# TensorE opens a quarter of the weights on its high part and waits for the low part where it reads it

## The chip, the cores and the metric

The kernel runs on one core of a Trainium2 chip. The metric is the device time of one execution in microseconds; of several executions the median is taken. All engines of the core (TensorE, VectorE, ScalarE, GpSimd, SyncE) run their own instruction streams and meet only at semaphores.

## The reference

Two blocks of a language model run one after the other on 256 tokens of width 1024, in fp32: two layers that mix three kinds of attention with a gated feed-forward, then one layer with block attention, a state-space scan and 16 routed experts. For this change the matrix products with weights matter:

```python
def hybrid_layer(x, ...):                 # twice
    h = rms_norm(x, norm1_g)
    z = h @ w_in                          # 17 slices feed three mixers
    ...
    y = (sigmoid(g_m) * (hm @ p_m) + sigmoid(g_a) * (ha @ p_a) + sigmoid(g_r) * (hr @ p_r))
    x = x + y @ w_out
    h2 = rms_norm(x, norm2_g)
    return x + (silu(h2 @ w_gate) * (h2 @ w_up)) @ w_down      # D_FF = 2816

def second_block(x, ...):
    proj = rms_norm(x, mix_norm_g) @ w_in
    ...
    x = x + (gate_a * y_a + gate_b * y_b) @ w_out
    x = x + hier_moe(rms_norm(x, ffn_norm_g), ...)             # 16 experts, 2 a token, D_FF 512
    x = x + sigmoid(x @ w_ple_gate) * (p @ w_ple_proj)
    return rms_norm(x, final_norm_g)
```

## The kernel before

All weights come from memory as a stream of *quarters*: 256 rows by 512 columns of fp32 (QK = 2 blocks of 128 rows, QC = 512 columns), 512 KB each. To multiply them nearly as exactly as fp32, but in the faster fp32r format, each quarter is split in two: the high part is the weight rounded to fp32r, the low part is what the rounding lost. The activations are split the same way. A product then has three terms: high weight by high activation, high weight by low activation, low weight by high activation.

A quarter passes through four engines. SyncE loads it into one of RING = 3 slots of `raw` (for experts, into a longer ring in `arena`). ScalarE copies it to the fp32r tile `w_hi` (function `high`, L1402) and counts `s_hi`; it first waits for the load and for `s_used`, which says that TensorE is done with the quarter three earlier. GpSimd subtracts `w_hi` from `raw` into `w_lo` (L1835, in four pieces of 256 columns, for the first 354 quarters; L1842, in one piece, for the 78 after that) and counts `s_lo`. TensorE multiplies, and counts `s_used` with the last matmul of the quarter. The next load into a slot of `raw` waits for `s_hi` and `s_lo` of the quarter that was there.

On TensorE, the function `quarter` waits for `s_lo`, which can only come after `s_hi`, and hands out both tiles. In `product` (matmuls at L671) a quarter is 12 matmuls: for each of TT = 2 tiles of 128 tokens, for each of the 2 row blocks, the three terms in turn. Each matmul loads 128 x 128 activations as its stationary operand and streams 512 columns of weights. A product over 1024 rows has four quarters, one over 512 rows two; the two token tiles gather in two banks, and ScalarE or VectorE read the first while the second is still being filled, on the signal `s_lin`. `claim` waits until a bank has been read. `down` (L982) is the second matrix of the feed-forward, in two quarters per group of 256 hidden columns. `gate_up` (L1178 where the weights are split) and `expert_down` (L1232) are those of the experts, over one or two token tiles; some experts' weights are used whole, without a split (L1175, L1198, L1248). L700 and L1288 are transposes. One matrix product (L747) has the weights as the stationary operand.

The first 356 quarters, up to about 1222 us, are called the front here; the experts and the last product follow. Every instruction of TensorE is written out in program order, and TensorE starts them in that order, each when its wait is met.

## Time and profile before

| | us |
|---|---|
| three runs: lowest, median, highest | 1620.61, 1624.04, 1632.10 |
| the profiled execution, span from its first to its last instruction | 1618.2 |
| the profiled execution's own time | not listed beside its span; the three runs lie 2.4, 5.8 and 13.9 above that span |
| TensorE, GpSimd, ScalarE, VectorE busy | 1532.6, 1261.5, 715.2, 696.8 |

The profile is of one execution. Busy time of an engine leaves out waits; TensorE's matmuls overlap in a pipeline, so their single durations add up to more than its busy time, and the distance from start to start tells their pace. In the rows, PE is TensorE's matmuls, PEld its weight loads, POOL GpSimd, ACT ScalarE, DVE VectorE, SP SyncE.

### The profile page before, as it was taken

Reading aid. Unit: us, or ns where it says so; the run is one execution under the profiler, and the core shown is the slowest. Engines: PE = TensorE matmul, PEld = TensorE weight load, DVE = VectorE, ACT = ScalarE, POOL = GpSimd, SP = SyncE. Lnnn points to the kernel's source line nnn. Section 1 sums busy time; section 2 is a strip of 40 time slices with the busy share of each in tenths; the row PEclk is TensorE's granted clock in tenths of the full one; section 3 lists DMA queues with packets and bytes.
Section 4 is the critical chain, followed back from the end, with each engine's and each line's share of the span. In section 5 each row is a group of like instructions: output and inputs, shape, how many; then the busy total and the mean of one; then the engine's idle time right before and its main releaser. Section 6 shows DMA issues by size and latency. Waiting matters only on the chain.

```text
span 1618.2 us, 21936 instructions
## 1 busy us (share of the span) xinstructions
PE 1532.6 (95%) x7018; PEld 1163.6 (72%) x7018; DVE 696.8 (43%) x1306; ACT 715.2 (44%) x879; POOL 1261.5 (78%) x1509
## 2 busy tenths in 40 slices
PE   7989999999999999989999998999999899999996
PEld 5767877788887777777788776878785656646634
DVE  3986844300127986844210036355544122122215
ACT  4544543544446544534544445546341422325323
POOL 7997898999999996969999997977591634529713
PEclk9999999999999999999999999998999999999998
DMA  6654454677765553445677664645364988899990
GB/s 223 214 176 117 132 157 141 195 217 220 216 199 169 165 155 106 143 133 153 203 212 214 183 220 133 186 140 166 92 204 144 350 331 323 340 382 398 396 363 39
DMA packets 95525, 333.83 MB, mean 206 GB/s; under 512 B 11136, under 2 KB 15760, under 8 KB 94384
## 3 DMA queue, kind: packets, MB, share of 16 engines
q1 hardware_dynamic: 88240, 307.26, 58.1%
q10 hardware_dynamic: 6048, 21.22, 3.8%
q0 software_dynamic: 1152, 4.19, 0.7%
q8 instruction: 56, 0.92, 0.3%
q14 instruction: 29, 0.24, 0.0%
HBM read 322.12 MB, written 21.00 MB: 212 GB/s over the span
## 4 chain that ended last, share of the span: by engine, by line
POOL 53%; PE 27%; issue 15%; DMA 2%; DVE 1%; ACT 1%; POOLq 1%; ACTq 0%; DVEq 0%; SPq 0%
POOL w_lo L1835 52%; PE bank L671 7%; PE bank L1178 6%; PE bank L1232 3%; PE bank L1175 3%; PE bank L1198 3%; PE bank L1248 2%; PE bank L1288 1%; DMA logits<-outputs_by_expert,tiny 1%; DMA arena<-in_experts 1%; POOL w_lo L1842 1%; ACT w_hi L1402 1%; POOLq L1830 1%; PE bank L1218 0%; PE bank L1073 0%
## 5 line engine op out<-in xcount | busy, mean ns | idle before, releaser
L1835 POOL TENSOR_TENSOR w_lo<-raw,w_hi 128x256 fp32r<-128x256 f32 x1416 | 1067.6, 795 | 139.0 <-ACT w_hi L1402 138.0
L671 PE MATMUL bank<-w_hi,hT 128*128 128x512 f32 x2240 | 716.2, 401 | 39.4 <-POOL w_lo L1835 11.8
L1402 ACT ACTIVATE w_hi<-raw 128x1024 fp32r<-128x1024 f32 x371 | 393.0, 1059 | 545.6 <-DMA raw<-in_stream 291.0
L671 PEld LDWEIGHTS bank<-w_hi,hT 128*128 128x128 f32 x2240 | 417.4, 191 | 142.5 <-POOL w_lo L1835 19.9
L671 PE MATMUL bank<-w_lo,hT 128*128 128x512 f32 x1120 | 443.3, 396 | 0.0
L671 PEld LDWEIGHTS bank<-w_lo,hT 128*128 128x128 f32 x1120 | 213.9, 191 | 47.3
L1842 POOL TENSOR_TENSOR w_lo<-arena,w_hi 128x1024 fp32r<-128x1024 f32 x61 | 144.6, 2385 | 129.8 <-ACT w_hi L1402 129.7
L982 PE MATMUL bank<-w_hi,mixT 128*128 128x512 f32 x352 | 109.9, 393 | 1.0 <-POOL w_lo L1835 1.0
L671 PE MATMUL bank<-w_hi,mixT 128*128 128x512 f32 x288 | 91.6, 399 | 3.9 <-POOL w_lo L1835 2.6
L1402 ACT ACTIVATE w_hi<-arena 128x1024 fp32r<-128x1024 f32 x61 | 63.9, 1057 | 59.4 <-PE bank L1178 31.1
L2246 DVE SCALAR_TENSOR_TENSOR arena<-bank,tiny,arena 128x256 f32<-128x256 f32 x44 | 21.1, 483 | 155.5 <-ACT arena L1558 143.0
L2254 DVE TENSOR_TENSOR mixT<-bank,mixT 128x512 fp32r<-128x512 f32 x22 | 15.2, 691 | 147.9 <-ACT mixT L1565 147.9
L982 PEld LDWEIGHTS bank<-w_hi,mixT 128*128 128x128 f32 x352 | 64.7, 188 | 17.5 <-issue 3.3
L982 PE MATMUL bank<-w_lo,mixT 128*128 128x512 f32 x176 | 68.7, 391 | 0.0
L671 PEld LDWEIGHTS bank<-w_hi,mixT 128*128 128x128 f32 x288 | 51.9, 188 | 18.3 <-POOL w_lo L1835 5.1
L1178 PE MATMUL bank<-w_hi,hT 128*128 128x512 f32 x160 | 53.4, 415 | 6.3 <-POOL w_lo L1842 6.3
L671 PE MATMUL bank<-w_lo,mixT 128*128 128x512 f32 x144 | 56.3, 391 | 0.0
L2483 DVE TENSOR_TENSOR arena<-bank,arena 128x256 f32<-128x256 f32 x28 | 11.9, 425 | 96.7 <-ACT arena L1715 96.7
L1232 PE MATMUL bank<-w_hi,mixT 128*128 128x512 f32 x160 | 51.7, 404 | 0.0
L1842 POOL TENSOR_TENSOR w_lo<-raw,w_hi 128x1024 fp32r<-128x1024 f32 x17 | 40.4, 2387 | 14.2 <-ACT w_hi L1402 14.2
L1178 PEld LDWEIGHTS bank<-w_hi,hT 128*128 128x128 f32 x160 | 30.2, 194 | 16.0 <-POOL w_lo L1842 8.2
L1715 ACT ACTIVATE arena<-bank 128x256 f32<-128x256 f32 x28 | 10.8, 384 | 69.4 <-PE bank L1198 54.9
(392 smaller groups left out, 1928.3 us busy)
## 6 DMA issues: line engine op xcount, KB each, us to landing
raw<-in_stream SPq DMA_DIRECT2D x357, 512.0 KB, 3.6
arena<-in_experts SPq DMA_DIRECT2D x154, 512.0 KB, 11.1
raw<-in_experts SPq DMA_DIRECT2D x38, 512.0 KB, 9.5
rows_by_expert<-in_blank ACTq DMA_DIRECT2D x56, 128.0 KB, 3.3
arena<-in_stream SPq DMA_DIRECT2D x9, 512.0 KB, 13.2
gates<-rows_by_expert SPq DMA_DIRECT2D x3, 1024.0 KB, 7.7
outputs_by_expert<-xn ACTq DMA_DIRECT2D x3, 1024.0 KB, 8.4
bias_skewed<-bias_windows SPq DMA_DIRECT2D x4, 512.0 KB, 4.8
```

Of the source, the lines that this page charges most:

```text
L671: mm = pe.matmul(LIN[t][:, :], lhs[:, a, k0 + k, t * P:(t + 1) * P], w[:, k, :], start=(k0 + k == 0 and n == 0), stop=(k0 + k == nk - 1 an ...
L982: mm = pe.matmul(AB[2 * t + n][:, :], hidden_t[:, a, k, t * P:(t + 1) * P], w[:, k, :], start=False, stop=True, skip_group_check=True)
L1175: mm = pe.matmul(b[:, :], lhs, w[:, k, :], start=(j == 0 and k == 0), stop=(j == 3 and k == 1))
L1178: mm = pe.matmul(b[:, :], hE[p % 2][:, a, QK * j + k, at], m[:, k, :], start=(j == 0 and k == 0 and i == 0), stop=(j == 3 and k == 1 and i ...
L1198: mm = pe.matmul(b[64 * g:64 * g + 64, :], xf[p % 2][:, c % 4, 64 * (c // 4):64 * (c // 4) + 64], w[g][:, k, :], start=(c == 0), stop=(c = ...
L1232: mm = pe.matmul(AB[2 * t + n][:, :], heT2[:, a, k, t * P:(t + 1) * P], m[:, k, :], start=(g == 0 and k == 0 and i == 0), stop=(g == 1 and ...
L1248: mm = pe.matmul(AB[1][64 * n:64 * n + 64, :], pair_he[:, k, 64 * g:64 * g + 64], w[n][:, k, :], start=(g == 0 and k == 0), stop=(g == 1 a ...
L1288: mm = pe.transpose(b[:, j * P:(j + 1) * P], v[:, t, k * P:(k + 1) * P], ident)
L1402: act.activation(w_hi[:, s, :], src, ACT.Copy).then_inc(s_hi, 1)
L1835: part = nc.gpsimd.tensor_tensor(w_lo[:, i, c], raw[:, i, c], w_hi[:, i, c].bitcast(F32), ALU.subtract)
L1842: nc.gpsimd.tensor_tensor(w_lo[:, i, :], src, w_hi[:, i, :].bitcast(F32), ALU.subtract).then_inc(s_lo, 1)
L2246: i = dve.scalar_tensor_tensor(he[:, t, :], LIN[t][:, GLU:2 * GLU], scale(t) if scale else tc(X_INV, t), gbuf[:, t, :], ALU.mult, ALU.mult)
```

## The change

TensorE no longer waits for the low part at the start of a quarter. It waits for the high part (`high_part`), runs high-part matmuls, and waits for the low part (`low_part`) at the first matmul that reads it. The new generator `by_parts` sets the order: with `apart`, each token tile runs its 4 matmuls with the high part and then its 2 with the low part; without it, all tiles' high matmuls come first and then all tiles' low ones. `apart` is set for the first and last quarter of a product, for j = 0 and 3 of an expert's `gate_up`, and for the last `down` of the feed-forward. The number of matmuls and weight loads, the tiles, and the engines' other streams stay as they were.

```diff
--- before.py
+++ after.py
@@ -627,17 +627,41 @@
 
         @block.tensor
         def _(pe):
-            lo, tr, ab = Count(s_lo), Count(s_td), Count(s_ad)
+            hi, lo, tr, ab = Count(s_hi), Count(s_lo), Count(s_td), Count(s_ad)
             la, ld, nx, rot = Count(s_la), Count(s_ld), Count(s_nx), Count(s_rot)
-            counts = [lo, tr, ab, la, ld, nx, rot]
             free = {}
 
-            def quarter():
+            def high_part():
+
+                pe.wait_ge(s_hi, hi.up())
+                return w_hi[:, (hi.n - 1) % RING, :].rearrange("p (k n) -> p k n", k=QK)
+
+            def low_part():
 
                 pe.wait_ge(s_lo, lo.up())
-                s = (lo.n - 1) % RING
-                return (w_hi[:, s, :].rearrange("p (k n) -> p k n", k=QK),
-                        w_lo[:, s, :].rearrange("p (k n) -> p k n", k=QK))
+                return w_lo[:, (lo.n - 1) % RING, :].rearrange("p (k n) -> p k n", k=QK)
+
+            def by_parts(tiles, high, low, early, apart):
+
+
+
+
+
+                hi_w, lo_w = high_part(), None
+                ends = {}
+                for t in range(tiles):
+                    early(t)
+                    for k in range(QK):
+                        for a in (0, 1):
+                            high(t, a, k, hi_w[:, k, :])
+                    if apart or t == tiles - 1:
+                        for u in ((t,) if apart else range(tiles)):
+                            lo_w = low_part() if lo_w is None else lo_w
+                            for k in range(QK):
+                                ends[u] = low(u, k, lo_w[:, k, :])
+                            if apart and u < tiles - 1:
+                                yield u, ends[u]
+                yield tiles - 1, ends[tiles - 1]
 
             def claim(b, reader):
                 if b in free:
@@ -662,15 +686,22 @@
                         if 0 < k0 and k0 + QK < nk:
                             transposed(feed[0], QK, k0 + QK)
                         pe.wait_ge(s_td, tr.back(1 if k0 + QK < nk else 0))
-                    hi, lw = quarter()
-                    for t in range(TT):
+                    ends_here = k0 + QK == nk
+
+                    def high(t, a, k, w):
+                        pe.matmul(LIN[t][:, :], lhs[:, a, k0 + k, t * P:(t + 1) * P], w,
+                                  start=(k0 + k == 0 and a == 0), stop=False)
+
+                    def low(t, k, w):
+                        return pe.matmul(LIN[t][:, :], lhs[:, 0, k0 + k, t * P:(t + 1) * P], w, start=False,
+                                         stop=(ends_here and k == QK - 1))
+
+                    def early(t):
                         if k0 == 0:
                             claim(t, reader)
-                        for k in range(QK):
-                            for n, (a, w) in enumerate(((0, hi), (1, hi), (0, lw))):
-                                mm = pe.matmul(LIN[t][:, :], lhs[:, a, k0 + k, t * P:(t + 1) * P], w[:, k, :],
-                                               start=(k0 + k == 0 and n == 0), stop=(k0 + k == nk - 1 and n == 2))
-                        if t == 0 and k0 + QK == nk:
+
+                    for t, mm in by_parts(TT, high, low, early, apart=(k0 == 0 or ends_here)):
+                        if t == 0 and ends_here:
                             mm.then_inc(s_lin, 1)
                     mm.then_inc(s_used, 1)
                     if between and k0 + QK == nk // 2:
@@ -738,15 +769,21 @@
 
                 pe.wait_ge(s_td, tr.back(1))
                 for i in range(2):
-                    hi, lw = quarter()
+                    def half(f):
+                        return LIN[f // 2][:, (f % 2) * SEQ:(f % 2 + 1) * SEQ]
+
+                    hi_w, lo_w = high_part(), None
                     for f in range(4):
                         if f % 2 == 0:
                             claim(f // 2, "act")
                         for k in range(QK):
-                            for n, (w, a) in enumerate(((hi, 0), (lw, 0), (hi, 1))):
-                                mm = pe.matmul(LIN[f // 2][:, (f % 2) * SEQ:(f % 2 + 1) * SEQ], w[:, k, f * P:(f + 1) * P],
-                                               cqT[:, a, k, :], start=(k == 0 and n == 0), stop=(k == QK - 1 and n == 2),
-                                               skip_group_check=True)
+                            for a in (0, 1):
+                                pe.matmul(half(f), hi_w[:, k, f * P:(f + 1) * P], cqT[:, a, k, :],
+                                          start=(k == 0 and a == 0), stop=False, skip_group_check=True)
+                        lo_w = low_part() if lo_w is None else lo_w
+                        for k in range(QK):
+                            mm = pe.matmul(half(f), lo_w[:, k, f * P:(f + 1) * P], cqT[:, 0, k, :], start=False,
+                                           stop=(k == QK - 1), skip_group_check=True)
                         if f == 1:
                             mm.then_inc(s_lin, 1)
                     mm.then_inc(s_used, 1)
@@ -973,14 +1010,15 @@
                 for n in range(2):
                     if halfway and n:
                         halfway()
-                    hi, lw = quarter()
-                    for t in range(TT):
+                    def add(t, a, k, w):
+                        return pe.matmul(AB[2 * t + n][:, :], hidden_t[:, a, k, t * P:(t + 1) * P], w,
+                                         start=False, stop=True, skip_group_check=True)
+
+                    def early(t):
                         if between and (n, t) == (1, 1):
                             between()
-                        for k in range(QK):
-                            for a, w in ((0, hi), (1, hi), (0, lw)):
-                                mm = pe.matmul(AB[2 * t + n][:, :], hidden_t[:, a, k, t * P:(t + 1) * P], w[:, k, :],
-                                               start=False, stop=True, skip_group_check=True)
+
+                    for t, mm in by_parts(TT, add, lambda t, k, w: add(t, 0, k, w), early, apart=between is not None):
                         if between and t == 0:
                             mm.then_inc(s_first, 1)
                     mm.then_inc(s_used, 1)
...
+                if split:
+                    def part(t, a, k, m, **flags):
+                        return pe.matmul(linear(t)[:, :], hE[p % 2][:, a, QK * j + k, t * P:(t + 1) * P], m, **flags)
+
+                    def high(t, a, k, m):
+                        part(t, a, k, m, start=(j == 0 and k == 0 and a == 0), stop=False)
+
+                    def low(t, k, m):
+                        return part(t, 0, k, m, start=False, stop=(j == 3 and k == 1))
+
+                    for t, mm in by_parts(n, high, low, early, apart=(j in (0, 3))):
+                        if t == 0 and j == 3 and n == TT:
+                            mm.then_inc(s_lin, 1)
+                    mm.then_inc(s_used, 1)
+                    return
...
+                for _, mm in by_parts(tiles_of(p), high, low, lambda t: None, apart=False):
+                    pass
                 mm.then_inc(s_used, 1)
...
```

## Rows read from the trace of the kernel before

**Rows 1.** The page: span, busy time of the engines, the chain by engine.

```profile
span 1618.2 us, 21936 instructions
...
PE 1532.6 (95%) x7018; PEld 1163.6 (72%) x7018; DVE 696.8 (43%) x1306; ACT 715.2 (44%) x879; POOL 1261.5 (78%) x1509
...
POOL 53%; PE 27%; issue 15%; DMA 2%; DVE 1%; ACT 1%; POOLq 1%; ACTq 0%; DVEq 0%; SPq 0%
```

**Rows 2.** The page's costliest groups: busy us, mean ns of one, idle before.

```profile
L1835 POOL TENSOR_TENSOR w_lo<-raw,w_hi 128x256 fp32r<-128x256 f32 x1416 | 1067.6, 795 | 139.0 <-ACT w_hi L1402 138.0
...
L1402 ACT ACTIVATE w_hi<-raw 128x1024 fp32r<-128x1024 f32 x371 | 393.0, 1059 | 545.6 <-DMA raw<-in_stream 291.0
```

**Rows 3.** The list of waits, whole run: us in total, times, longest.

```profile
ACT w_hi L1402 <- PE bank L671: 241.5, 117, 7.6
...
PEld bank L671 <- POOL w_lo L1835: 25.0, 37, 2.7
...
PEld bank L1178 <- POOL w_lo L1842: 15.1, 7, 4.3
```

**Rows 4.** Busy time by stretches: us, PE, PEld, DVE, ACT, POOL, clock, DMA, GB/s.

```profile
300.00:480.00 180.00, 178.26 (x804) 145.63 (x803) 26.39 (x44) 83.99 (x103) 175.07 (x251) 1.00 0.71 215
480.00:830.00 350.00, 333.46 (x1596) 270.04 (x1595) 213.38 (x376) 172.55 (x209) 309.46 (x403) 0.99 0.52 157
830.00:940.00 110.00, 110.00 (x493) 88.38 (x492) 10.67 (x20) 49.93 (x58) 107.96 (x155) 1.00 0.68 201
...
1440.00:1547.00 107.00, 105.12 (x430) 60.92 (x428) 22.54 (x55) 42.33 (x57) 75.38 (x32) 1.00 1.03 401
```

**Rows 5.** GpSimd in order of time, two stretches: start, us, what, idle before.

```profile
89.64 30.56 POOL L1835 TENSOR_TENSOR w_lo<-raw,w_hi 128x256 fp32r<-128x256 f32 x35 [1.23 <-ACT w_hi L1402]
...
834.44 33.63 POOL L1835 TENSOR_TENSOR w_lo<-raw,w_hi 128x256 fp32r<-128x256 f32 x48 [0.37 <-ACT w_hi L1402]
```

**Rows 6.** TensorE's weight loads in order of time, at one quarter's end and the next.

```profile
521.10 0.19 PEld L671 LDWEIGHTS bank<-w_lo,hT 128*128 128x128 f32 x1
521.33 0.41 PEld L671 LDWEIGHTS bank<-w_hi,hT 128*128 128x128 f32 x2
...
524.05 0.41 PEld L671 LDWEIGHTS bank<-w_hi,hT 128*128 128x128 f32 x2
```

**Rows 7.** The same view, where loads waited for the low part in the front.

```profile
101.49 0.30 PEld L671 LDWEIGHTS bank<-w_hi,hT 128*128 128x128 f32 x2 [1.98 <-POOL w_lo L1835]
...
106.04 0.30 PEld L671 LDWEIGHTS bank<-w_hi,hT 128*128 128x128 f32 x2 [1.96 <-POOL w_lo L1835]
...
161.01 0.30 PEld L671 LDWEIGHTS bank<-w_hi,hT 128*128 128x128 f32 x2 [1.05 <-POOL w_lo L1835]
...
1088.30 0.30 PEld L671 LDWEIGHTS bank<-w_hi,hT 128*128 128x128 f32 x2 [2.72 <-POOL w_lo L1835]
```

**Rows 8.** All engines in order of time, at three quarters that open an expert.

```profile
1260.06 2.94 ACT L1402 ACTIVATE w_hi<-arena 128x1024 fp32r<-128x1024 f32 x3
1261.20 7.00 POOL L1842 TENSOR_TENSOR w_lo<-arena,w_hi 128x1024 fp32r<-128x1024 f32 x3 [17.67 <-ACT w_hi L1402]
1263.59 0.50 PEld L1178 LDWEIGHTS bank<-w_hi,hT 128*128 128x128 f32 x2 [4.30 <-POOL w_lo L1842]
...
1324.03 0.30 PEld L1178 LDWEIGHTS bank<-w_hi,mixT 128*128 128x128 f32 x2 [3.12 <-POOL w_lo L1842]
...
1387.79 0.30 PEld L1178 LDWEIGHTS bank<-w_hi,hT 128*128 128x128 f32 x2 [3.12 <-POOL w_lo L1842]
```

**Rows 9.** The chain that ended last, among the experts: start, us, what.

```profile
1263.60 4.84 PE bank L1178 x12
...
1535.35 11.18 DMA arena<-in_experts
```

**Rows 10.** Busy time by stretches, as in rows 4, after two of those waits.

```profile
1264.00:1268.00 4.00, 4.00 (x11) 3.14 (x11) 0.00 (x0) 0.00 (x0) 4.00 (x2) 0.56 1.05 368
...
1388.00:1392.00 4.00, 4.00 (x19) 3.25 (x19) 0.42 (x1) 1.06 (x1) 4.00 (x2) 1.00 1.04 415
```

More of the change, by code:

```diff
@@ L1156, in gate_up, with linear, early @@
                 n, split = tiles_of(p), s not in WHOLE
-                if split:
-                    hi, lw = quarter()
-                else:
-                    w = whole_quarter(s)
                 if p >= 0 and g == 0 and (n == TT or j % 2 == 0):
                     pe.wait_ge(s_td, ready[p][j // (1 if n == TT else 2)])
-                for t in range(n) if only is None else (only,):
+                def linear(t):
+                    return LIN[t if n == TT else g]
+                def early(t):
                     i = t if n == TT else g
-                    b = LIN[i]
-                    at = slice(t * P, (t + 1) * P)
                     if (p, g, j) == (-1, 0, 0):
@@ L1182, in gate_up @@
                 if only != 0:
-                    mm.then_inc(s_used if split else s_whole, 1)
+                    mm.then_inc(s_whole, 1)
             def gate_up_pair(p, j):
@@ L1227, in expert_down, with part, high, low @@
                         pe.wait_ge(s_flush, flushed_before(p))
-                hi, lw = quarter()
-                for t in range(tiles_of(p)):
-                    for k in range(QK):
-                        for i, (a, m) in enumerate(((0, hi), (1, hi), (0, lw))):
-                            mm = pe.matmul(AB[2 * t + n][:, :], heT2[:, a, k, t * P:(t + 1) * P], m[:, k, :],
-                                           start=(g == 0 and k == 0 and i == 0), stop=(g == 1 and k == 1 and i == 2),
-                                           skip_group_check=True)
+                def part(t, a, k, m, **flags):
+                    return pe.matmul(AB[2 * t + n][:, :], heT2[:, a, k, t * P:(t + 1) * P], m, skip_group_check=True, **flags)
+                def high(t, a, k, m):
+                    part(t, a, k, m, start=(g == 0 and k == 0 and a == 0), stop=False)
+                def low(t, k, m):
+                    return part(t, 0, k, m, start=False, stop=(g == 1 and k == 1))
+                for _, mm in by_parts(tiles_of(p), high, low, lambda t: None, apart=False):
+                    pass
                 mm.then_inc(s_used, 1)
@@ L1362, in _ @@
             acts, pp, xr = Count(s_act), Count(s_pp), Count(s_x)
-            counts += [acts, xr]
             pe.wait_ge(s_dist, 32)
```

12 lines of the change are left out of this document (5 added, 7 removed).

## Prediction

> **What bounds the kernel now.** I read the page's head first: 1618.2 us of span, TensorE busy for 95% of it and GpSimd for 78%, and a chain that ended last which lies 53% on GpSimd and 27% on TensorE [rows 1]. Nearly all of GpSimd's share is one line, L1835, which makes a quarter's low part in four pieces, 1416 pieces of 795 ns [rows 2]. Two engines share the bound, so the second view is the busy time by stretches. From 300 to 480 us and from 830 to 940 us, the feed-forward stages, GpSimd is busy for 175.07 of 180 us and 107.96 of 110 us: there it sets the pace and nothing on TensorE can. From 480 to 830 us it is busy for 309.46 of 350 us, TensorE for 333.46: there TensorE mostly sets it, and GpSimd waits for ring slots that TensorE has not yet released [rows 4].
>
> The pace of each: 12 weight loads, one before each of a quarter's 12 matmuls, lie between 521.33 and 524.05 us, so a quarter costs TensorE 2.72 us, 0.227 us a matmul [rows 6]. GpSimd, unbroken, makes 48 pieces in 33.63 us, 2.80 us a quarter; beside a busy VectorE, 35 pieces in 30.56 us, 3.49 us a quarter [rows 5]. They are close, and whoever falls behind waits.
>
> Third, the list of waits, for what the change can touch at all: TensorE's weight loads waited 25.0 us at L671 for the low part (37 times, 2.7 us the longest) and 15.1 us at L1178 (7 times) [rows 3]. These 40.1 us are the ceiling: 2.5% of the time.
>
> **The change part by part.** The work stays: the same 12 matmuls and loads in a quarter, the same four pieces, no DMA added or moved. Three things change.
>
> *The first wait of a quarter moves from the low part to the high part.* ScalarE's copy takes 1.06 us [rows 2], and the low part is ready a whole GpSimd quarter, 2.80 us or more, after it. Where TensorE stands waiting, it can run the high matmuls ahead. With `apart` (first and last quarter of a product) that is the 4 of the first token tile, 4 x 0.227 = 0.91 us; then it waits, with 8 matmuls (1.82 us) still behind the low part. Without `apart`, and always in `down` but its last, 8 run ahead and 4 follow: 1.82 us gained. So no wait gives back more than 0.91 or 1.82 us, and a wait shorter than that goes wholly.
>
> *Successive waits on one unbroken GpSimd run do not add up.* At 101.49 and 106.04 us the loads waited 1.98 and 1.96 us [rows 7], but both lie within the unbroken 30.56 us of GpSimd that begin at 89.64 us [rows 5]. Its low parts come when they come; only the quarter that ends the run finishes earlier. Through 300 to 480 us and 830 to 940 us the same holds for the entire stretch. I therefore count runs, not waits. In the line of time of the weight loads, seven such runs in the front hold a wait of over 1 us, the first at 101.49, the next at 161.01, the last at 1088.30 us [rows 7]. Six end in a quarter with `apart`, one in a middle quarter: 6 x 0.91 + 1.82 = 7.3 us. The remaining waits at L671 are short and lie mostly in GpSimd's stretches. Their bounds are 0 and 25.0 - 7.3 = 17.7 us; as they are nearer to the stretches where nothing is to be had, I take 1.5 us.
>
> What is gained so is kept, because between those runs TensorE is the late one: ScalarE's high copy itself waited 241.5 us in 117 waits for TensorE to release a slot [rows 3], so an earlier TensorE means an earlier copy, low part and DMA.
>
> *The experts.* Three quarters that open an expert of two token tiles find TensorE waiting: 4.30 us at 1263.59 and 3.12 us each at 1324.03 and 1387.79 us [rows 8]. In the first, the high copy starts at 1260.06 and the low part at 1261.20, so the high part is there 2.4 us before TensorE starts. All three are `apart`: 3 x 0.91 = 2.7 us. Later waits at L1178 I count at nothing: from 1440 to 1547 us the DMA engines are wholly busy at 401 GB/s [rows 4], and the chain shows TensorE reaching 1535.35 us and then a weight transfer for 11.18 us [rows 9]. A TensorE that is early there waits longer for the same transfer. That cover is also why I count at nothing any price of the new order in that stretch.
>
> *One more wait per quarter, and another order of matmuls.* 432 low waits stay and 432 high waits come. A wait rides on the weight load that needs it: at 521.10 and 521.33 us, where one quarter ends and the next begins with its wait satisfied, loads start 0.23 us apart as inside a quarter [rows 6]. So I cost a satisfied wait at nothing. The bounds are 0 and one weight load that is not overlapped, about 0.19 us in those rows. Behind the waiting load are queued this quarter's low matmuls, then the next tile or the transposes; before, the same stood behind a wait that began earlier, so nobody waits longer for them. The slot's release and the signal to the evictions stay on the last matmuls; `apart` in the last quarter keeps the first tile's signal ahead of the second tile.
>
> **The sum.** 7.3 + 1.5 + 2.7 = 11.5 us. The profiled span of 1618.2 would become about 1606.7. What lies around that span is not listed by itself; the median of the three runs is 5.8 us above it and the lowest 2.4 us, so I set the gain against the median: 1624.04 - 11.5 = 1612.5, rounded to 1612 us.
>
> **The rivals.**
>
> *Absorbed.* GpSimd's total is a floor, and head starts won before 300 us are handed back in its stretches. For it: the chain lies 53% on GpSimd. Against it: GpSimd still stands idle for 40 of the 350 us from 480 to 830. If the front keeps only its last run (0.91 us) and the experts' waits are lost to their DMA, about 1623 us. To this belongs that the change hardly acts: 44 waits over 0.15 us at these two lines, for 432 quarters.
>
> *More than the caps.* After the 4.30 us wait the matmuls ran at a granted clock of 0.56 from 1264 to 1268 us, that is at 1.2 GHz for much of it; after an equal 3.12 us wait at 1387.79 it was 1.00 [rows 10]. The 12 matmuls of the first took 4.84 us [rows 9] in place of 2.72. Putting four matmuls into the wait could keep the clock: up to 2.1 us there and somewhat less at 1324. With 3.5 us of that and 4 us rather than 1.5 from the short waits: 1624 - 17.5, about 1606 us. The same skill page, section "Why this matters for your kernels", warns against idle gaps between bursts of matmuls; the trace agrees at 1264 us and not at 1388.
>
> *All stalls go.* Were GpSimd not the limit behind each wait, 40.1 us would go: 1584 us. The stretches in which it is 97% busy speak against that.
>
> *Slower: the new wait exposes a weight load.* In the middle of a quarter, the first low load would start only when its wait has been looked at, and the array would stand for up to 0.19 us. At all 432 quarters that is 82 us: 1624 + 82 - 11.5, about 1694 us. It outweighs the gain from 11.5 / 0.19 = 61 quarters on. Only the even spacing at satisfied waits speaks against it, and that is strong.
>
> **How the numbers follow.** The forecast (1608 to 1619) has 0.46, absorbed 0.21, more than the caps 0.22, all stalls 0.05, slower 0.06. A change of 1%, 16.2 us, is about what a measurement of this kernel can tell from none, as its three runs reach from 1620.61 to 1632.1 us. Over 1% faster is below 1607.8 us: 0.22 + 0.05 = 0.27. Slower by over 1%: 0.06. Within: 0.67. The range goes from 1598 (the short waits giving 12 us in place of 1.5, and the clock 3.5 us) to 1625 (absorbed, and some waits paying), which leaves out the two far rivals and little else.
>
> **What would show it.** In the changed profile, the waits of the high matmuls should name ScalarE's copy and be few; low matmuls should wait in mid-quarter, mostly near 830 to 940 us, at no more than before in total. At the runs named above, the low part's wait should be shorter by some 0.9 us and the quarter should end 1.8 us after it rather than 2.7. GpSimd's busy time should stay within a few us of 1261.5, its idle time fall by what the span loses. The loads between high and low should stay 0.23 us apart; 0.4 us there would make the slower rival right. A gain far over 12 us would mean that GpSimd was waiting for TensorE in stretches that I took for its own.

## The result and the profile after

The changed kernel takes 1615.44 us, the median of 19 runs, beside 1624.0 us for the kernel before in 19 runs: a ratio of 0.995, 95% interval 0.9929 to 0.9971. The profiled execution took 1616.38 us, of which 1614.6 us are the span; that of before had 3.6 us more. In every run whose span is listed the time is 1.8 to 1.9 us above the span, so the profiled execution of before took some 1620.0 us, 4.0 us less than its median, and that of the change 0.9 us more than its own. This pair of traces can show 3.6 of the 8.6 us that lie between the medians, not more.

The page of the changed kernel: its head, the chain by engine, and the two groups that answer to [rows 2]. L1888 is now the line of GpSimd's low part in the front, L1455 that of ScalarE's high copy.

```profile
span 1614.6 us, 21936 instructions
...
PE 1531.2 (95%) x7018; PEld 1166.3 (72%) x7018; DVE 705.7 (44%) x1306; ACT 713.8 (44%) x879; POOL 1271.1 (79%) x1509
...
POOL 54%; PE 27%; issue 14%; DMA 2%; DVE 1%; ACT 1%; POOLq 1%; ACTq 0%; DVEq 0%; SPq 0%
...
L1888 POOL TENSOR_TENSOR w_lo<-raw,w_hi 128x256 fp32r<-128x256 f32 x1416 | 1077.1, 799 | 129.5 <-ACT w_hi L1455 127.7
L1455 ACT ACTIVATE w_hi<-raw 128x1024 fp32r<-128x1024 f32 x371 | 392.9, 1059 | 554.8 <-DMA raw<-in_stream 285.1
```

Read the GpSimd group first. Before, its 1416 pieces were busy for 1067.6 us with 139.0 us of idle time ahead of them [rows 2]; together 1206.6 us. Now it is 1077.1 and 129.5 us: again 1206.6 us. GpSimd waits 9.5 us less and works 9.5 us longer on the same pieces. In this pair of executions the front ends where it ended.

The list of waits of the changed kernel (us in total, times, longest) gives the same answer from TensorE's side. A product's low matmuls are now at L696 and its high ones at L692; L1211 is the experts' line.

```profile
ACT w_hi L1455 <- PE bank L696: 245.9, 128, 7.4
PEld bank L696 <- POOL w_lo L1888: 24.6, 23, 2.8
...
PEld bank L692 <- ACT w_hi L1455: 5.4, 5, 1.8
PEld bank L1211 <- POOL w_lo L1895: 5.1, 4, 1.6
```

In the front, 25.0 us of waits for the low part [rows 3] became 24.6 us, and 5.4 us of waits for the high copy came beside them. Among the experts 15.1 us [rows 3] became 5.1 us. ScalarE waits for TensorE's release as long as before.

The weight loads of the changed kernel in order of time, at the places of [rows 7], at the quarter of [rows 6], and at two openings of [rows 8]:

```profile
101.20 0.30 PEld L696 LDWEIGHTS bank<-w_lo,hT 128*128 128x128 f32 x2 [1.79 <-POOL w_lo L1888]
...
105.78 0.76 PEld L696 LDWEIGHTS bank<-w_lo,hT 128*128 128x128 f32 x4 [1.08 <-POOL w_lo L1888]
...
161.71 0.30 PEld L696 LDWEIGHTS bank<-w_lo,hT 128*128 128x128 f32 x2 [0.16 <-POOL w_lo L1888]
...
517.99 1.77 PEld L692 LDWEIGHTS bank<-w_hi,hT 128*128 128x128 f32 x8
519.80 0.87 PEld L696 LDWEIGHTS bank<-w_lo,hT 128*128 128x128 f32 x4
...
1091.67 0.30 PEld L696 LDWEIGHTS bank<-w_lo,hT 128*128 128x128 f32 x2 [1.82 <-POOL w_lo L1888]
...
1323.10 0.30 PEld L1211 LDWEIGHTS bank<-w_lo,mixT 128*128 128x128 f32 x2 [1.56 <-POOL w_lo L1895]
...
1384.38 0.30 PEld L1211 LDWEIGHTS bank<-w_lo,hT 128*128 128x128 f32 x2 [1.57 <-POOL w_lo L1895]
```

The change acts as it says: the wait sits in mid-quarter and is shorter at these places, at the last one of the front by 2.72 - 1.82 = 0.90 us, near 161 us by 1.05 - 0.16 = 0.89, near 106 us by 1.96 - 1.08 = 0.88 and near 101 us by 1.98 - 1.79 = 0.19. Yet the total of the front is the same, so elsewhere the waits grew. The list of waits from 0 to 300 us, before and then after, and from 480 to 830 us, before and then after:

```profile
PEld bank L671 <- POOL w_lo L1835: 12.6, 15, 2.1
PEld bank L696 <- POOL w_lo L1888: 11.3, 10, 2.7
...
PEld bank L671 <- POOL w_lo L1835: 7.6, 12, 1.7
PEld bank L696 <- POOL w_lo L1888: 10.2, 9, 2.8
```

The waits are fewer and the longest of them longer. The longest now are 2.71 us at 225.13, in a quarter that waited 2.06 us before, and 2.76 us at 699.18, in a quarter that did not wait for its low part before.

The new wait is free where it is already met: eight high loads begin at 517.99 us, and the low load after them at 519.80, 1.81 us later or 0.226 us a load.

Busy time by stretches of the changed kernel, columns as in [rows 4]:

```profile
300.00:480.00 180.00, 178.61 (x801) 146.28 (x800) 25.00 (x47) 83.71 (x102) 174.07 (x248) 0.99 0.70 212
480.00:830.00 350.00, 333.03 (x1598) 270.32 (x1597) 211.72 (x376) 172.11 (x208) 315.77 (x405) 0.99 0.52 157
830.00:940.00 110.00, 110.00 (x499) 91.00 (x499) 10.74 (x20) 50.06 (x60) 108.67 (x156) 1.00 0.67 202
```

From 480 to 830 us GpSimd ran two instructions more than before, but it needed 315.77 us for its 405, where it had needed 309.46 us for 403. The longer pieces are seen here too.

### The profile page after: what moved, and what is told of

Its sections match the earlier page's. It is cut to its first block, busy times and chain, and to the rows that moved or that the text cites. A ratio compares the mean times of both kernels' runs of the same rounds, so it can differ in the third digit from the quotient of the medians.

```text
span 1614.6 us, 21936 instructions
## 1 busy us (share of the span) xinstructions
PE 1531.2 (95%) x7018; PEld 1166.3 (72%) x7018; DVE 705.7 (44%) x1306; ACT 713.8 (44%) x879; POOL 1271.1 (79%) x1509
## 4 chain that ended last, share of the span: by engine, by line
POOL 54%; PE 27%; issue 14%; DMA 2%; DVE 1%; ACT 1%; POOLq 1%; ACTq 0%; DVEq 0%; SPq 0%
POOL w_lo L1888 54%; PE bank L1211 5%; PE bank L692 4%; PE bank L1279 3%; PE bank L1229 3%; PE bank L1248 3%; PE bank L696 2%; PE bank L1302 2%; PE bank L1342 1%; DMA arena<-in_experts 1%; DMA logits<-outputs_by_expert,tiny 1%; POOL w_lo L1895 1%; ACT w_hi L1455 1%; POOLq L1883 1%; PE bank L1268 0%
## 5 line engine op out<-in xcount | busy, mean ns | idle before, releaser
L1888 POOL TENSOR_TENSOR w_lo<-raw,w_hi 128x256 fp32r<-128x256 f32 x1416 | 1077.1, 799 | 129.5 <-ACT w_hi L1455 127.7
L1455 ACT ACTIVATE w_hi<-raw 128x1024 fp32r<-128x1024 f32 x371 | 392.9, 1059 | 554.8 <-DMA raw<-in_stream 285.1
L692 PE MATMUL bank<-w_hi,hT 128*128 128x512 f32 x2240 | 599.8, 400 | 22.6 <-DVE hT L1996 5.2
L692 PEld LDWEIGHTS bank<-w_hi,hT 128*128 128x128 f32 x2240 | 420.2, 192 | 118.4 <-issue 14.4
L696 PE MATMUL bank<-w_lo,hT 128*128 128x512 f32 x1120 | 329.1, 396 | 11.9 <-POOL w_lo L1888 11.9
L696 PEld LDWEIGHTS bank<-w_lo,hT 128*128 128x128 f32 x1120 | 211.4, 190 | 63.8 <-POOL w_lo L1888 19.0
L1014 PE MATMUL bank<-w_hi,mixT 128*128 128x512 f32 x352 | 90.2, 397 | 7.1 <-DVE mixT L2307 7.1
L1455 ACT ACTIVATE w_hi<-arena 128x1024 fp32r<-128x1024 f32 x61 | 64.0, 1057 | 60.0 <-PE bank L1211 26.9
L692 PE MATMUL bank<-w_hi,mixT 128*128 128x512 f32 x288 | 78.5, 396 | 1.4 <-DVE xn L2273 1.3
L692 PEld LDWEIGHTS bank<-w_hi,mixT 128*128 128x128 f32 x288 | 52.6, 188 | 14.3 <-issue 1.8
L1014 PE MATMUL bank<-w_lo,mixT 128*128 128x512 f32 x176 | 48.7, 395 | 0.0
L696 PE MATMUL bank<-w_lo,mixT 128*128 128x512 f32 x144 | 44.3, 393 | 3.9 <-POOL w_lo L1888 3.9
L1211 PE MATMUL bank<-w_hi,hT 128*128 128x512 f32 x160 | 45.9, 418 | 1.7 <-DVE hT L2569 1.7
L1279 PE MATMUL bank<-w_hi,mixT 128*128 128x512 f32 x160 | 43.4, 405 | 0.0
L1014 PEld LDWEIGHTS bank<-w_lo,mixT 128*128 128x128 f32 x176 | 33.6, 191 | 7.2
```

Source lines behind the costliest of these rows:

```text
L692: pe.matmul(LIN[t][:, :], lhs[:, a, k0 + k, t * P:(t + 1) * P], w, start=(k0 + k == 0 and a == 0), stop=False)
L696: return pe.matmul(LIN[t][:, :], lhs[:, 0, k0 + k, t * P:(t + 1) * P], w, start=False, stop=(ends_here and k == QK - 1))
L1014: return pe.matmul(AB[2 * t + n][:, :], hidden_t[:, a, k, t * P:(t + 1) * P], w, start=False, stop=True, skip_group_check=True)
L1211: return pe.matmul(linear(t)[:, :], hE[p % 2][:, a, QK * j + k, t * P:(t + 1) * P], m, **flags)
L1279: return pe.matmul(AB[2 * t + n][:, :], heT2[:, a, k, t * P:(t + 1) * P], m, skip_group_check=True, **flags)
L1455: act.activation(w_hi[:, s, :], src, ACT.Copy).then_inc(s_hi, 1)
```

## The experiments

Each was timed beside the kernel before on the same chip; a ratio is to that kernel, with its 95% interval. One table serves most of them. It has, from the page of each profiled execution, the group of GpSimd's front pieces: busy time, idle time before, and their sum, which is when the front's last piece is done (within some 2 us); and the span less that sum, which is all that comes behind. "Early" means that a quarter opens on the high part. Each row is one execution, and single executions of one kernel lie up to 22 us apart, so a row tells where an execution spent its time, and only rows that agree within a group tell the groups apart.

Part of that spread goes with the granted clock. In the 19 runs of the changed kernel the six of at most 1611.27 us show a mean granted clock of 0.985 to 0.988, the three of over 1623 us 0.980 to 0.981; a straight line through the 19 has 1.5 us for each 0.001.

| kernel | front | experts | busy | idle | sum | behind | ratio |
|---|---|---|---|---|---|---|---|
| before | late | late | 1067.6 | 139.0 | 1206.6 | 411.6 | 1 |
| e1 | late | late | 1068.3 | 136.0 | 1204.3 | 412.2 | 1.0 |
| e3 | late | early | 1069.2 | 137.5 | 1206.7 | 407.9 | 0.9997 |
| e2 | early | late | 1074.8 | 132.5 | 1207.3 | 414.4 | 1.001 |
| after | early | early | 1077.1 | 129.5 | 1206.6 | 408.0 | 0.995 |
| e5 | early | early | 1073.4 | 131.6 | 1205.0 | 408.9 | 0.9974 |
| e6 | early | early | 1074.3 | 130.4 | 1204.7 | 410.4 | 0.9931 |
| e9, two pieces | late | late | 967.0 | 228.1 | 1195.1 | 416.7 | 0.9925 |
| e12, two pieces | late | early | 966.0 | 233.8 | 1199.8 | 410.0 | 0.9926 |
| e7, two pieces | early | early | 962.7 | 231.9 | 1194.6 | 408.3 | 0.991 |
| e10, two pieces | early | early | 965.8 | 231.5 | 1197.3 | 409.0 | 0.9881 |

### The parts of the change

**The order alone** (e1): the new order of matmuls, with both waits at the opening as before.

```diff
-def by_parts(tiles, high, low, early, apart):
+def by_parts(tiles, high, low, early, apart, at_open=False):
...
-hi_w, lo_w = high_part(), None
+hi_w, lo_w = high_part(), low_part() if at_open else None
```

Every caller passes at_open=True, and attention's own loop calls low_part() at its opening.

> The new order of matmuls (high parts of a tile or of both tiles, then low parts), with both waits at the opening of every quarter; nothing is left out. Theory (the early opening makes the gain): no gain, 1624 us, -3 to +4 us against before, and TensorE's weight loads wait some 40 us for the low part, all at high-part matmuls. Rival (the order itself, fewer changes of the streamed weights, makes it): about 1615 us, as the change. Rival (a wait in the load's way costs): over 1630 us.

Measured: 1619.15 us, ratio 1.0 (0.9968 to 1.0031), and a table row like that of before. No effect of the order by itself shows, and by the interval it is at most some 5 us either way. So what the change does is put down to the later wait.

**The front alone** (e2): at_open=True for the two loops of the experts only.

> Early opening in the front alone; in the experts both waits stand at the opening. Theory: the front holds some 4 to 6 us of the gain, 1618 to 1620 us; the three long waits at the experts are back to 4.3 and 3.1 us. Rival (the two profiled executions show no difference at the front's end, 1218.3 and 1218.7 us, so all of it comes from the experts): 1624 us.

Measured: 1624.12 us, ratio 1.001 (0.9984 to 1.0035). The front's early opening gains nothing that can be measured: by the interval at most 2.6 us. In its trace GpSimd idles 132.5 us in place of 139.0 and is busy 1074.8 us in place of 1067.6.

**The experts alone** (e3): at_open=True for the front's loops, both waits at the opening in attention's.

> Early opening in the experts alone. Theory: 3 to 5 us, 1619 to 1621 us, with the three long waits 0.9 us shorter each and the weight transfers still wholly busy at the end. Rival (all of the gain from the experts): 1615 us. Rival (the weight transfers take it back): 1624 us.

Measured: 1619.38 us, ratio 0.9997 (0.9971 to 1.0024), in us from 4.7 faster to 3.9 slower. Its time can't tell 4 us from none; its trace can, with 407.9 us behind the front, where the three traces with a late opening among the experts have 411.6 to 414.4. With two pieces it is the same: 416.7 us in e9, 408.3 to 410.0 in e7, e10 and e12.

**The change once more** (e5), unedited, beside e6 to e8.

> The change itself once more, beside the same executions of the kernel before as the runs that follow. Theory (the change is worth 8 us, front and experts together): 0.993 to 0.997 of before. Rival (front alone and experts alone measured 1.001 and 1.000 of before, so the change is worth less than its first comparison said): 0.997 to 1.001.

Measured: 1615.2 us, ratio 0.9974 (0.9949 to 0.9998): 0.3 to 8.3 us faster. The first measurement's 0.9929 to 0.9971 overlaps it; together they put the gain at some 5 to 8 us.

### Is the wait the bound at all?

**No wait for the low part** (e4): TensorE's third set of matmuls reads the high part, so that it never waits for GpSimd; ScalarE waits for the low part before it overwrites a slot.

```diff
 def low_part():
-    pe.wait_ge(s_lo, lo.up())
-    return w_lo[:, (lo.n - 1) % RING, :].rearrange("p (k n) -> p k n", k=QK)
+    lo.up()
+    return w_hi[:, (lo.n - 1) % RING, :].rearrange("p (k n) -> p k n", k=QK)
...
     act.wait_ge(s_used, used.up())
+    act.wait_ge(s_lo, hi.n - RING + 1)
```

> The change, and TensorE never waits for the low part: its third matmuls read the high part in place of the low one, so the low-part term is left out of the result and replaced; GpSimd makes the low part as before, and ScalarE waits for it before it overwrites the slot. Theory (behind most waits GpSimd is the limit, since loads into the ring wait for the low part too): 1596 to 1612 us, with the feed-forward from 300 to 480 us no more than 4 us shorter. Rival (all 40 us of waits were there to be had): 1584 us or less. Rival (the change already has all): 1615 us.

Measured: 1622.66 us, ratio 1.0002 (0.9979 to 1.0025). Every wait of TensorE for the low part in the front is gone and the time is that of before; the theory asked for 1596 to 1612 us and falls. In its profiled execution the front's last piece even came later, at 1076.1 + 141.4 = 1217.5 us, with 404.1 us behind it. Two groups of its page:

```profile
L1456 ACT ACTIVATE w_hi<-raw 128x1024 fp32r<-128x1024 f32 x371 | 392.9, 1060 | 560.0 <-DMA raw<-in_stream 310.9
L1889 POOL TENSOR_TENSOR w_lo<-raw,w_hi 128x256 fp32r<-128x256 f32 x1416 | 1076.1, 800 | 141.4 <-ACT w_hi L1456 140.2
```

GpSimd's pieces are as long as in the other kernels that open early: 1076.1 us. The high copy waits 310.9 us for the quarter's DMA, where it was 291.0 us [rows 2]; SP issues that DMA only when GpSimd has made the low part of the quarter that the raw slot held before (sp.wait_ge on s_lo). This would fit a ring that goes round at GpSimd's pace, but e2, with TensorE's waits in place, has 314.2 us there, so the number doesn't show it.

Two other things changed in e4. Its 12 runs show a granted clock of 0.974 to 0.979, the 31 runs of the change (with e5) 0.979 to 0.988; at the 1.5 us for 0.001 found above, the 0.007 between the means is an estimated 10 us. And TensorE waits longer for VectorE: in the front these waits come to 45.6 us, in the changed kernel to 33.4. Those for VectorE's hT at a product, e4 first, then the change:

```profile
PEld bank L692 <- DVE hT L1997: 13.8, 5, 5.1
...
PEld bank L692 <- DVE hT L1996: 7.1, 4, 4.1
```

So the low waits went without the kernel getting faster, but e4 does not tell whether GpSimd's pace, VectorE or the clock took the gain back.

**Three of four pieces** (e8): after the first three quarters GpSimd makes 768 of a quarter's 1024 columns. The low part of the last 256 columns is left out.

```diff
...
-for j in range(LOW_PARTS):
+for j in range(LOW_PARTS - 1):
```

> The change with GpSimd making three of a quarter's four pieces in the front: the low part of the last 256 columns is left out after the first three quarters. It takes a quarter of GpSimd's work away and nothing else. Theory (GpSimd's pace, with the ring's loads behind it, is what limits the front where TensorE waits): the front ends 25 to 45 us earlier and TensorE's waits for the low part go to under 10 us. Rival (TensorE or the chains through VectorE and ScalarE limit the front just as closely): under 15 us.

Measured: 1573.99 us, ratio 0.9719 (0.9698 to 0.9739). GpSimd makes 351 pieces fewer and the kernel is 45 us faster. The busy time on its page, GpSimd's group (12 further pieces, of the first three quarters, have a line of their own), and a line of its list of waits:

```profile
PE 1517.4 (97%) x7018; PEld 1162.8 (74%) x7018; DVE 644.5 (41%) x1306; ACT 713.4 (45%) x879; POOL 1015.2 (65%) x1158
...
L1894 POOL TENSOR_TENSOR w_lo<-raw,w_hi 128x256 fp32r<-128x256 f32 x1053 | 810.8, 799 | 335.1 <-ACT w_hi L1455 333.6
```

```profile
ACT w_hi L1455 <- PE bank L696: 354.9, 194, 6.7
```

Now GpSimd idles for 335.1 us and the high copy waits longer for TensorE, 354.9 us: TensorE has become the late one. But VectorE too is relieved: it is busy for 644.5 us for the same 1306 instructions, 61 us less than in the change (705.7), and TensorE's waits for it in the front fall from 33.4 to 21.2 us. So e8 shows that GpSimd's work bounds the front. Whether it does so as the maker of the low parts or by holding up VectorE beside it, and with VectorE TensorE, e8 does not separate; this rival was not tested by itself.

### What GpSimd's time is made of

**Two pieces** (e7): the change, and GpSimd makes each quarter in two pieces of 512 columns.

```diff
-LOW_PARTS = 4
+LOW_PARTS = 2
```

> The change with the low part made in two pieces of 512 columns instead of four of 256. One piece of 1024 took 2.39 us and four of 256 2.80 us, so a quarter should cost GpSimd about 2.5 us where VectorE is quiet. Theory (GpSimd's pace is the floor of the feed-forward): both feed-forward stages shorten to TensorE's pace, some 4 to 6 us each, while VectorE waits longer for each piece elsewhere; net 1605 to 1615 us. Rival (ring and loads are the floor, not GpSimd): the stages keep their 191 us, and the whole becomes slower than the change by VectorE's longer waits.

Measured: 1604.63 us, ratio 0.991 (0.9888 to 0.9932). GpSimd's group on its page, and a line of its list of waits:

```profile
L1888 POOL TENSOR_TENSOR w_lo<-raw,w_hi 128x512 fp32r<-128x512 f32 x708 | 962.7, 1388 | 231.9 <-ACT w_hi L1455 229.4
```

```profile
ACT w_hi L1455 <- PE bank L696: 350.6, 184, 7.3
```

GpSimd is busy for 114 us less, but the front's last piece comes only 12 us sooner (1194.6 against 1206.6): its idle time grows by 102 us, and the copy waits 350.6 us for TensorE. That is no floor of TensorE alone: in e8 the copy waits as long for it, 354.9 us, and the front ends some 31 us sooner still. What differs is VectorE, busy for 719.4 us in e7 and 644.5 in e8; TensorE's waits for it in the front come to 40.0 and 21.2 us.

**The kernel before with two pieces** (e9), so as to price the change on this base.

> The kernel before with the low part in two pieces of 512 columns. The change with two pieces measured 0.991 of before. Theory (the change's gain comes from the experts alone, about 4 us, and GpSimd's pieces are a separate term): 0.993 to 0.996, some 4 us slower than with the change. Rival (with a faster GpSimd the early opening is worth nothing): 0.991.

Measured: 1612.66 us, ratio 0.9925 (0.9895 to 0.9955). The ratio of e7 was 0.991, so by the ratios the change is worth 2.4 us on this base, with intervals that overlap. The medians are 8 us apart, but the two ran on different chips, and that of before was 1623.83 us here and 1619.45 us beside e7. In the traces nothing of that lies in the front (1195.1 and 1194.6 us); behind it 416.7 us became 408.3.

**One VectorE operation moved to ScalarE** (e6). After the change one of VectorE's smallest operations, the next layer's 128x8 product, took 10.46 us. The changed kernel at that place in order of time, VectorE first, then GpSimd, then TensorE's weight loads:

```profile
950.47 10.46 DVE L2326 TENSOR_TENSOR small<-small 128x8 f32<-128x8 f32 x1
...
919.22 41.69 POOL L1888 TENSOR_TENSOR w_lo<-raw,w_hi 128x256 fp32r<-128x256 f32 x60 [0.36 <-ACT w_hi L1455]
968.31 2.81 POOL L1888 TENSOR_TENSOR w_lo<-raw,w_hi 128x256 fp32r<-128x256 f32 x4 [7.41 <-ACT w_hi L1455]
...
961.58 1.36 PEld L1014 LDWEIGHTS bank<-w_hi,mixT 128*128 128x128 f32 x4 [6.61 <-DVE mixT L2307]
```

GpSimd's unbroken run ends at 919.22 + 41.69 = 960.91 us and the VectorE operation at 950.47 + 10.46 = 960.93. TensorE then stands 6.61 us for the VectorE work queued behind it, and GpSimd 7.41 us for what TensorE releases. e6 makes the product on ScalarE, column by column:

```diff
+act.wait_ge(s_sm, 16 + 32 * (l + 1))
+for k in range(KT):
+    g = small[:, L_N1 + k:L_N1 + k + 1]
+    i = act.activation(g, g, ACT.Copy, scale=small[:, N1_FACTOR + k:N1_FACTOR + k + 1])
+i.then_inc(s_arg, 1)
...
-g = small[:, L_N1:L_N1 + KT]
-dve.tensor_tensor(g, g, small[:, N1_FACTOR:N1_FACTOR + KT], ALU.mult).then_inc(s_arg, 1)
```

> The change, and the tiny product of the next layer's gains (128 x 8, two inputs in SBUF), which took VectorE 10.46 us beside GpSimd's unbroken run in the changed kernel and 4.04 or 0.37 us before, is made by ScalarE in 8 instructions instead. Theory (VectorE waits at the feed-forward's end for a break in GpSimd's run, which the change makes longer, and so gives back part of the gain): 4 to 8 us faster than the change. Rival (the wait is chance, and TensorE or GpSimd takes it elsewhere): within 2 us of the change.

Measured: 1609.36 us, ratio 0.9931 (0.9909 to 0.9952), 5.8 us below the change itself on the same chip. The intervals of the two still touch, and e6's profiled execution took 1616.86 us, 7.5 us more than its median: its trace shows the long operation gone but not where 5.8 us would come from. The profiled run shows a granted clock of 0.979, the other five 0.985 to 0.987. So the gain is likely, its place open.

**Both** (e10): the change, two pieces, and the product on ScalarE.

> The change, two pieces, and the gains' product on ScalarE: the two edits that measured faster than the change, together. Theory (they are separate terms, 10 us and up to 4 us): 0.987 to 0.991. Rival (with two pieces VectorE finds its breaks anyway): 0.991 as with two pieces alone.

Measured: 1605.79 us, ratio 0.9881 (0.985 to 0.9911). This beats the kernel before by some 19 us, and lies below the interval of the change. Beside e7's 0.991 (0.9888 to 0.9932) it doesn't tell whether the product on ScalarE adds anything.

**One piece** (e11): as e10, with LOW_PARTS = 1.

> The same with the low part in one piece of 1024 columns, 2.39 us a quarter. Theory (GpSimd's total is the floor): GpSimd's busy time in the front falls to some 900 us and the front shortens again, 0.983 to 0.989. Rival (VectorE's instructions wait up to 2.4 us for a piece to end and the chains of norms and attention grow by more): 0.992 or slower.

Measured: 1647.02 us, ratio 1.014 (1.0102 to 1.0178): slower, as the rival had it. From its page:

```profile
PE 1534.4 (93%) x7018; PEld 1170.8 (71%) x7018; DVE 762.4 (46%) x1304; ACT 717.5 (44%) x895; POOL 1078.3 (66%) x447
...
L1893 POOL TENSOR_TENSOR w_lo<-raw,w_hi 128x1024 fp32r<-128x1024 f32 x354 | 884.1, 2504 | 348.9 <-ACT w_hi L1455 347.4
```

GpSimd has its least work of all, 884.1 us, and the front ends 36 us later than in e10 (1233.0 against 1197.3). VectorE is busy for 762.4 us, with e10 at 717.7 us for the same 1304 instructions, and TensorE's waits for VectorE in the front come to 76.5 us, in e10 to 42.9: beside pieces of 2.5 us it is VectorE that is late, and TensorE behind it.

**The early opening among the experts only** (e12): as e10, with the front's loops of e3.

> Two pieces, the gains' product on ScalarE, and the early opening in the experts alone; the front waits for both parts at the opening. Theory (the front's early opening is given back as longer GpSimd pieces): the same as with the early opening everywhere, within 3 us, and GpSimd's pieces in the front some 5 us shorter in sum. Rival (with two pieces GpSimd is no longer the floor and the front's early opening pays): 5 to 9 us slower.

Measured: 1612.82 us, ratio 0.9926 (0.9897 to 0.9954), 7 us above e10, as its rival had it. Here, where GpSimd is faster, the front's early opening seems to pay. The intervals of e10 and e12 overlap by 0.0014, and the traces place 2.5 us of it in the front and 1.0 us behind. The theory's other half failed: GpSimd's pieces are not some 5 us shorter than in e10 but as long, 966.0 and 965.8 us.

## Why the prediction was right in its number and wrong in its front

The time came out 3.4 us above the forecast and inside the span of 1608 to 1619 us that the likeliest case allowed. The sum behind it does not hold: 11.5 us were made of 8.8 in the front and 2.7 among the experts, and the traces show about 0 and about 4. That the number came out so near is luck as far as the front goes.

**The failed step** is "What is gained so is kept, because between those runs TensorE is the late one". The gains were there as priced, 0.89 and 0.90 us at two of the named places. They were not kept: the waits for the low part came back at other quarters, from 480 to 830 us with 10.2 us in place of 7.6, and the front's total was 24.6 us after 25.0. By its time the early front alone (e2) gains at most 2.6 us of the 8.8.

In order of time the head start can be seen to come and go. The low part of the 85th quarter was ready at 319.2 and 319.8 us in e1 and e3, and at 315.6 to 316.8 us in the four traces with an early front, e2, after, e5 and e6. That of the last, the 354th, was ready at 1206.0 and 1208.5 us, and at 1206.4 to 1209.0 us. (The kernel before, with its own order of matmuls, was ahead of them all at the 85th, with 314.4 us, and level at the last, with 1208.3.)

The row of ScalarE that I leaned on, 241.5 us of waits for TensorE [rows 3], shows that TensorE is late at many quarters; it does not show that an earlier release shortens the whole.

The term was also miscounted, and too low. In the order of the changed kernel the last wait of over 1 us lies in a quarter without `apart` in three of the seven runs, those at 106, 226 and 575 us, not in one; with their caps, and where a wait was shorter than its cap the wait, that makes 8.5 us in place of 7.3, and still more that was not kept.

**GpSimd's side of it.** In the four traces of four pieces with an early front, GpSimd's idle time averages 131.0 us, in the three with a late one 137.5: 6.5 us less. In the same traces its pieces average 1074.9 us against 1068.4: 6.5 us more. The two groups do not overlap (1073.4 to 1077.1 and 1067.6 to 1069.2), and e1 and e2 share chip and code but for the place of the wait.

I sorted all 1416 pieces of each trace by whether a VectorE instruction of over 0.1 us ran at the same time. Durations of neighbouring pieces overlap a little, so only their means are compared.

| | pieces alone, mean ns | beside VectorE, mean ns |
|---|---|---|
| late: before, e1, e3 | 742, 741, 736 | 838, 837, 838 |
| early: after, e2, e5, e6 | 739, 741, 740, 742 | 848, 849, 844, 847 |

Pieces alone cost the same in both. Those beside VectorE are no more in number (766 to 792 against 781 to 794), but cost 6 to 12 ns more each, 4 to 9 us in all. So what GpSimd idled less, it spent on pieces beside VectorE. That this is why the front ends where it ended is argued, not shown: in e7 GpSimd was busy for 114 us less and the front ended only 12 us sooner, so a microsecond of GpSimd's busy time is not one of the front. Why each such piece costs more after the change was not tried, and the cause of the loss stays open.

The Trainium skill, page "SBUF — State Buffer", section "SBUF: two separate sides", says that GpSimd shares one pair of ports with VectorE, and that a VectorE instruction with two inputs in SBUF and a GpSimd instruction that reads SBUF exclude each other: the one that starts first keeps the pair for its whole length and the other is blocked. The traces agree that they hold each other up, with 837 to 849 ns a piece beside VectorE and 736 to 742 alone. They go further: the 128x8 operation of 10.46 us outlasted some 15 pieces of 0.70 us, not one.

**"Absorbed" describes the front.** Its phrase that GpSimd's total is a floor fits e8, and neither e8 nor e4 proves it. Its evidence against, 40 us of idle GpSimd from 480 to 830 us, was read wrongly: idle time of GpSimd is not time that TensorE fills by waiting less. e4 leaves GpSimd idle for 141.4 us, with TensorE waiting for none of its low parts. Its other half, that the experts' waits are lost to their DMA, is wrong for most of them.

**The experts: right in mechanism, too small.** Behind the front, the three traces of four pieces with a late opening have 411.6 to 414.4 us, the four with an early one 407.9 to 410.4 (after, e3, e5, e6): 3.9 us less on the mean, for the 2.7 forecast. One term was left at zero that belonged in: the clock after the wait. Two steps of the changed kernel's chain that ended last, and its busy time by stretches at the openings of [rows 8]:

```profile
1263.61 3.78 PE bank L1211 x8
...
1530.04 12.75 DMA arena<-in_experts
```

```profile
1264.00:1268.00 4.00, 4.00 (x13) 3.13 (x13) 0.02 (x1) 0.51 (x1) 4.00 (x2) 0.56 1.04 368
...
1323.10:1327.10 4.00, 4.00 (x18) 3.29 (x19) 0.42 (x1) 1.20 (x2) 4.00 (x2) 1.00 1.03 407
1384.40:1388.40 4.00, 4.00 (x18) 3.27 (x19) 0.42 (x1) 1.14 (x2) 4.00 (x2) 1.00 1.03 412
```

At 1264 us the granted clock is 0.56 in both kernels [rows 10], and the hidden matmuls are all that is won: 8 are left on the chain there, in 3.78 us, where there were 12 in 4.84 [rows 9]. At the second and third opening the changed kernel has 1.00, all of 2.4 GHz, twice. The kernel before has 0.70, part of it at 1.2 GHz, from 1324 to 1328 us and 1.00 from 1388 to 1392:

```profile
1324.00:1328.00 4.00, 3.97 (x12) 3.06 (x13) 0.00 (x0) 0.19 (x1) 4.00 (x2) 0.70 1.03 409
```

e1 has it the other way round, at its own second and third opening:

```profile
1322.00:1326.00 4.00, 3.60 (x17) 2.98 (x18) 0.34 (x1) 0.85 (x2) 4.00 (x3) 1.00 1.03 407
1385.00:1389.00 4.00, 4.00 (x12) 3.10 (x12) 0.00 (x0) 0.00 (x0) 4.00 (x2) 0.57 1.03 409
```

By the starts of the matmuls, such a quarter, up to the first matmul of the next one, took 4.28 and 3.01 us in before, 2.98 and 4.56 in e1, 2.98 and 4.35 in e2, 4.28 and 3.00 in e9: with a late opening, one of the two is slow each time. In the nine traces with an early one (after, e3, e5 to e8, e10 to e12) neither is: all 18 of these openings show 1.00. So three hidden sets of matmuls, 3 x 0.91, and one slow quarter less, 1.3 to 1.6 us, give 4.0 to 4.3 us. "More than the caps" had named this mechanism with up to 2.1 us at the first opening, where it does not occur, and somewhat less at the second. Of the gain, part is handed on as foreseen: the weight transfer of the chain took 11.18 us from 1535.35 [rows 9] and now takes 12.75 us from 1530.04.

**The other expectations.** The waits of the high matmuls name ScalarE's copy and are few: 5. The low waits total no more than before, but they did not gather from 830 to 940 us: with TensorE and GpSimd tied there, the waits of that stretch went to none, and from 480 to 830 us they grew. "GpSimd's busy time within a few us of 1261.5" failed, at 1271.1; that line was the one sign in the list that something in the front went otherwise. "All stalls go" and the exposed weight load are excluded, the first by e4 and the second by the 0.226 us between loads.

**What stays open.** The timed gain is some 5 to 8 us and the traces account for about 4, all of it behind the front. The traces were of executions that lie up to 4.0 us below the median (before) and up to 7.5 us above it (e6), so a gain of a few us in the front could hide in them. No experiment could place the rest: e3 alone should show 4 us and by its ratio shows 0.5, with 4.7 still in its interval; e2 shows 1.6 us the other way. What bounds the front, GpSimd's pace as the maker of the low parts or VectorE held up beside it, was not separated either. Whether the two parts help each other, as e10 against e12 hints, would need shorter intervals than these.

## What to carry to other kernels

A stall of the busiest engine is worth what it says only if its supplier has time to spare: before pricing waits, take the wait away altogether (e4) or the supplier's work (e8), see which one moves the end, and read in the same traces what else moved, here the granted clock and VectorE. Follow a head start along the whole run: it can be there at one quarter and gone some hundred quarters on. A wait that can't be shortened can still be filled with work that is ready, and at a long one the clock that is kept can be worth more than the work.

## What the runs showed of the hardware

- A TensorE weight load with its own wait, already met, costs nothing that can be seen: 0.226 us between loads, as inside a quarter.
- A two-input VectorE operation of 128x8 can take from 0.37 us (at 949 us in the kernel before) to 10.46 us (at 950 us in the changed one) beside an unbroken run of GpSimd; it ended with the run.
- Larger pieces cost GpSimd less, but not the kernel: 1416 pieces of 256 columns are busy for 1077.1 us, 708 of 512 for 962.7, 354 of 1024 for 884.1. Of these three sizes the kernel is quickest at 512 (1604.63 to 1605.79 us) and slowest at 1024 (1647.02 us), where VectorE is busy for 762.4 us in place of 717.7.
- After a wait of 3.12 to 3.33 us with nothing to do, TensorE's next quarter ran at a granted clock of 0.57 to 0.71 at one of two like places and at 1.00 at the other, and which it was changed from trace to trace (4 traces); with four matmuls ahead of a wait of 1.56 us or so it was 1.00 at both (9 traces).
- The time of a run goes with its granted clock: 1607.14 us at 0.986 and 1625.78 us at 0.980 are the ends of the changed kernel's 19 runs.
